# Nine 512-column units of the first experts' down weights fetched ahead, and the final norm's weights fetched later

## The chip, the core and the metric

The kernel runs on one core of a Trainium2 chip. The metric is the device time of one execution in microseconds; lower is better. The core has a matrix engine (TensorE, PE in the rows), VectorE (DVE), ScalarE (ACT), GpSimd (POOL) and SyncE (SP). Weights lie in the chip's main memory and are brought into the core's own memory by 16 DMA engines. A transfer is issued by SP or by POOL; both have a queue of their own, and all transfers share the 16 engines.

## What is computed

One inference step of a decoder layer for 320 tokens (256 of one prompt, 8 x 8 of a running batch) in float32: a mixer of two linear-attention branches, and then a mixture of 32 experts, of which each token takes 4. Cut to what matters here:

```python
x = x + merged @ w_o
h2 = _rms(x, norm2_w)
logits = h2 @ w_router + b_router              # top 4 of 32, softmax over the 4
gu = xblk @ w_gate_up[e] + b_gate_up[e]        # 1024 -> 2048, expert by expert
gate, up = minimum(gu[:, :1024], 7), clip(gu[:, 1024:], -7, 7)
hmid = (up + 1.0) * (gate * sigmoid(1.702 * gate))
y = hmid @ w_down[e] + b_down[e]               # 1024 -> 1024, weighted, added to x
return _rms(x, norm_f_w), states...
```

An expert's weights are 8 MB (gate and up) and 4 MB (down), read once for up to 64 tokens of that expert.

## The kernel before

The program is written engine by engine; the order on each engine is the order of the code, and semaphores hold an engine until others are done. The mixer runs first, to about 375 us; its panels of weights and work tensors lie in `ring`, a memory of 128 partitions x 32768 float32. Then the expert stage uses `ring` as eight places of 4096 columns. A *piece* is what one place holds: 128 partitions x 4096 float32, 2 MB. An expert is six pieces, four of gate and up (chunks 0 to 3) and two of down (chunks 4 and 5). The experts come in fours ("quads", 24 pieces) and in pairs inside a quad: `QUAD_ORDER` lists a pair's four plus four gate/up pieces and then its two plus two down pieces. Piece g of a quad lies in place g mod 8. So pieces 22 and 23 of the first quad are the two down pieces of the fourth expert, at the end of the second pair.

SP issues every piece. `load(g, first)` (L473) starts one transfer that raises `e_full[p]`; TensorE waits for that, uses the piece in 16 matmul instructions of 512 columns, written in pairs by `halves` (`gate_up`, `down_chunk`; the matmuls are those of L701), and raises `e_free[p]`, for which SP waits before it fills the place again. The first eight pieces are loaded during the end of the mixer, as parts of the ring come free: pieces 3, 1, 2, 0, 6, 7 before 334 us and pieces 4 and 5 when the last output projection (`wo11`) is done. Piece 8 comes in two halves. From then on each load waits for its place. The loop `load_quad` does this for the other seven quads.

TensorE's work on a pair is gate/up of its first expert, turning the result, gate/up of the second, then the four down pieces; matmuls that gather tokens and scatter the results of the pair before lie between them.

POOL issues what is small: among it, when the last upward projection (`ua7`) is done, the weights of the second norm (`n2b`, `n2s`) and of the final norm (`nfb`, `nfs`), each as a broadcast of one row to 128 partitions and as two half rows to 64 partitions each (L599 to L604). All six raise `s_late`, which VectorE awaits before `norm_rows` (L1994) writes the normed activations `h2`. The final norm's weights are used at the very end (L2141).

Memory that several tensors share in turn matters here: `hTb` holds the transposed activations of the mixer and the router, later `y_sl` (outputs of a pair) and `GTs` (turned gates); `oABb` holds a branch's output, then `n2b` and `nfb`, one result `hm[1]`, and the selection matrix; `h2b` holds `h2`.

Of the kernel before, what the change touches and what calls it, by code (L numbers as in the profile page):

```python
# [16 lines left out]
ALU = mybir.AluOpType  # L17
# [3 lines left out]
D = 1024  # L21
# [7 lines left out]
TOK = PROMPT + BATCHES * STEPS  # L29
# [94 lines left out]
def build(nc, x_prompt, x_sample, state_gdn, state_gdn_conv, state_gla, norm1_w, w_in, conv_w, a_log, dt_bias,  # L124
# [3 lines left out]
    with ExitStack() as ctx:  # L128
# [3 lines left out]
        def sem(name):  # L132
            return ctx.enter_context(nc.semaphore(name))

        def flat(t, a, shape):

            n = 1
            for k in shape:
                n *= k
            v = t[:, a:a + n]  # L140
            if len(shape) == 1:
                return v
            names = "abcd"[:len(shape)]
            return v.rearrange("p (" + " ".join(names) + ") -> p " + " ".join(names),
                               **dict(zip(names[1:], shape[1:])))
# [138 lines left out]
        y_sl = flat(hTb, 0, (D,))  # L284
        Psel = flat(oABb, 2 * D, (3, 2 * SLOTS))
        Gsel = flat(qkgb, 3 * 512, (3, 2 * SLOTS))
        GTs = flat(hTb, 1792, (TOK,))

        hm = [flat(zgb, 2048, (4, 2, SLOTS)), flat(oABb, 0, (4, 2, SLOTS))]
        gbuf, ubuf, sbuf_ = (flat(qkgb, 512 * i, (4, 2, SLOTS)) for i in range(3))  # L290
# [3 lines left out]
        gate_all = flat(vflat, 3 * NCOL, (3, NCOL))  # L294
        h2 = flat(h2b, 0, (2, D))
        h2s = flat(h2b, 2 * D, (512,))
        xr = flat(h2b, 2 * D + 512, (D,))
        xs = flat(xbuf, 2 * D, (512,))
        bdn = zgb[0:EXPERTS, D:2 * D]
        b_raw = flat(h2b, 3200, (512,))  # L300
        bcol = flat(masks, 0, (4, 128))
        n2b, nfb = oABb[:, 0:D], oABb[:, D:2 * D]
        n2s, nfs = flat(vflat, 1024, (512,)), flat(xbuf, 2 * D + 512, (512,))

        PRE, FMB, DN = (0, 1), (2, 3), (4, 5)
        SC, SC_END = [7, 6, 5, 4, 7], [7, 6, 5, 4, 0]
# [4 lines left out]
        e_full = [sem(f"piece_full{p}") for p in range(PIECES)]  # L311
        e_free = [sem(f"piece_free{p}") for p in range(PIECES)]
        half_free, half_full = sem("first_half_free"), sem("first_half_full")
        pfull = [sem(f"pfull{i}") for i in range(8)]
        pfree = [sem(f"pfree{i}") for i in range(8)]
        s_x = [sem(f"x_in{i}") for i in range(3)]
# [47 lines left out]
        def full(eng, name):  # L364

            b, u = PSUM_USE[name]
            eng.wait_ge(pfull[b], u + 1)
            return bank[b]
# [44 lines left out]
        def expert_chunk(e, c):  # L413

            w, r, i = (w_gate_up, 256 * c, 2) if c < GU else (w_down, 512 * (c - GU), 4)
            rows_of = w[0][bass.ds(e, 1), r:r + 128 * i, :]
            return rows_of.rearrange("e (p i) n -> p (e i n)", i=i)
# [4 lines left out]
        def chunk(p):  # L422
            return ring[:, 4096 * p:4096 * p + 4096]
# [10 lines left out]
        def _(sp):  # L434
# [35 lines left out]
            def load(g, first):  # L470

                p, (e, c) = g % PIECES, QUAD_ORDER[g]
                sp.dma_start(chunk(p), expert_chunk(first + e, c)).then_inc(e_full[p], 16)  # L473
# [6 lines left out]
            sp.wait_ge(out_sem, 16 * 6)  # L480
            load(6, 0)
            load(7, 0)
            full(sp, "wo11")
            load(4, 0)
            load(5, 0)
            e, c = QUAD_ORDER[PIECES]
            sp.wait_ge(half_free, 1)
            sp.dma_start(chunk(0)[:, 0:2048], expert_chunk(e, c)[:, 0:2048]).then_inc(half_full, 16)
            sp.wait_ge(e_free[0], 1)
            sp.dma_start(chunk(0)[:, 2048:4096], expert_chunk(e, c)[:, 2048:4096]).then_inc(e_full[0], 16)  # L490
            for g in range(PIECES + 1, 4 * CHUNKS):
                sp.wait_ge(e_free[g % PIECES], g // PIECES)
                load(g, 0)

            def load_quad(i, first):
                for g in range(4 * CHUNKS):
# [24 lines left out]
        def _(pool):  # L521
# [75 lines left out]

            full(pool, f"ua{KD - 1}")
            pool.dma_start(n2b, norm2_w.to_broadcast([128, D])).then_inc(s_late, 16)  # L599
            pool.dma_start(nfb, norm_f_w.rearrange("(a d) -> a d", a=1).to_broadcast([128, D])).then_inc(s_late, 16)  # L600
            for f in range(2):
                r, c = slice(64 * f, 64 * f + 64), slice(512 * f, 512 * f + 512)
                pool.dma_start(n2s[r, :], norm2_w[:, c].to_broadcast([64, 512])).then_inc(s_late, 16)
                pool.dma_start(nfs[r, :], norm_f_w.rearrange("(a d) -> a d", a=1)[:, c].to_broadcast([64, 512])  # L604
                               ).then_inc(s_late, 16)

            full(pool, "lg1")
            step(pool.memset(y_sl, 0.0), moe_zero)
            step(pool.memset(GTs, 0.0), moe_zero)


        @block.tensor
        def _(pe):
# [84 lines left out]
            def halves(o, lhs, w, start, stop, width=512):  # L698

                for f in range(2):  # L700
                    mm = pe.matmul(o[64 * f:64 * f + 64, 0:width], lhs, w[f] if isinstance(w, list) else  # L701
                                   w[:, width * f:width * f + width], start=start, stop=stop)
                return mm
# [546 lines left out]
                    mm = pe.transpose(bank[FMB[q]][:, 128 * j:128 * j + 128], pre[:, q, j:512:4], ident[:, :])  # L1250
                mm.then_inc(t_full[q], 1)

            def down_chunk(x, e, i, c, start=False):

                p, u = piece(e, c)
                if start:
                    pe.wait_ge(half_full, 16)
                pe.wait_ge(e_full[p], i * (16 * USES) + (16 * u + 16))
                for j in range(4):
                    mm = halves(bank[DN[x]], hm[x][:, j, c - GU, :], chunk(p)[:, D * j:D * j + D], c == GU and j == 0,  # L1260
                                c == CHUNKS - 1 and j == 3)
                mm.then_inc(e_free[p], 1)


# [2 lines left out]
            pe.wait_ge(cnt_ready, 1)  # L1267
            its = pe.value_load(nit[0:1, 0:1], min_val=QUADS, max_val=QUADS * ROUNDS)

            def pair(i, h, start):  # L1270
                n = i * 2 + h

                pe.wait_ge(gtr_done, n + 1)
                pe.wait_ge(xg_done, n * 2 + 2)


                def scatters(part):

                    if part == 0:
                        pe.wait_ge(yt_done, n * 2 + 1)  # L1280
                    if part == 2:
                        pe.wait_ge(acc_done, n * 5 + 1)
                    for j in ((0, 1), (2, 3), (4,))[part]:
                        scatter(j, SC[j])

                def tokens(part):

                    if part == 0:
                        pe.wait_ge(acc_done, n * 5 + 5)
                        pe.wait_ge(p_ready, n + 1)  # L1290
                        sample_tokens(h2s, (7, 6))
                    if part == 1:
                        next_tokens(0, 0)
                        next_tokens(1, 0).then_inc(g_full[7], 1)
                    if part == 2:
                        next_tokens(0, 1)

                gate_up(0, 2 * h, i, None if start else scatters, start)
                for q in range(2):
                    pe.wait_ge(pre_done[q], n * 2 + 1)  # L1300
                    turn_pre(q)
                gate_up(1, 2 * h + 1, i, scatters if start else tokens)
                if not start:
                    next_tokens(1, 1).then_inc(g_full[6], 1)
                for q in range(2):
                    pe.wait_ge(pre_done[q], n * 2 + 2)
                    turn_pre(q)
                pe.wait_ge(acc_done, n * 5 + 4)
                pe.wait_ge(hm_ready, n * 2 + 1)
                for c in range(GU, CHUNKS):  # L1310
                    down_chunk(0, 2 * h, i, c, start and c == GU)
                if not start:
                    pe.wait_ge(gm_ready, n + 1)
                    turn_gates()
                pe.wait_ge(hm_ready, n * 2 + 2)
                down_chunk(1, 2 * h + 1, i, GU)
                if start:
                    for part in range(3):
                        tokens(part)
                    next_tokens(1, 1).then_inc(g_full[6], 1)  # L1320
                    pe.wait_ge(gm_ready, n + 1)
                    turn_gates()
                down_chunk(1, 2 * h + 1, i, GU + 1)

            for h in range(2):
                pair(0, h, h == 0)
            with pe.Fori(1, its) as i:
                for h in range(2):
                    pair(i, h, False)
# [342 lines left out]
        def _(dve):  # L1672
# [318 lines left out]
            def norm_rows(s):  # L1991

                v, w, out = (x_tm[:, s, :], n2b[:, :], h2[:, s, :]) if s < 2 else (xs, n2s, h2s)
                step(STT(out=out, in0=v, scalar=rs[:, 3 + s:4 + s], in1=w, op0=ALU.mult, op1=ALU.mult))  # L1994

            def top4(s):

# [67 lines left out]
            for f in range(2):  # L2065
                dve.wait_ge(xt_full[f], 1)
                step(TTo(xTe[:, 4 * f:4 * f + 4, :], p3(bank[f], 4, 128), last(n2p[:, 4 * f:4 * f + 4], 128), ALU.mult),
                     xg_done)
            dve.wait_ge(s_late, 96)
            for s in range(3):  # L2070
                norm_rows(s)
            for s in range(3):
# [8 lines left out]
            def scattered(n, j, b, i):  # L2081
                dve.wait_ge(sc_full[j], n + 1)
                v = x_tm[:, j // 2, 512 * (j % 2):512 * (j % 2) + 512] if j < 4 else xs
                link(TTo(v, v, bank[b][:, :], ALU.add), acc_done, n * 5 + i)  # L2084
# [49 lines left out]
                    pair(q, hh)  # L2134
            for i, j in enumerate(LAST):
                scattered(its * 2, j, SC_END[j], i + 1)
            for i, s in enumerate((0, 2, 1)):
                dve.wait_ge(fin_act, i + 1)
                step(V.reciprocal(rs[:, s:s + 1], rs[:, s:s + 1]))
                v, w = (x_tm[:, s, :], nfb) if s < 2 else (xs, nfs)  # L2140
                step(STT(out=v, in0=v, scalar=rs[:, s:s + 1], in1=w, op0=ALU.mult, op1=ALU.mult), fin_dve)  # L2141
# [27 lines left out]
```

## Time and profile before

| | |
|---|---|
| time, median of 3 runs | 1313.44 us (1313.15 to 1314.51) |
| the profiled execution: its time, its span | 1314.09 us, 1312.4 us |
| TensorE busy | 1265.6 us, 96% of the span |
| VectorE, ScalarE, GpSimd busy | 425.9, 240.9, 35.7 us |
| moved by DMA | 447.89 MB, mean 341 GB/s |
| of the chain that ended last: TensorE, DMA | 77%, 18% |

The span is from the first to the last instruction; the time of the execution has what lies around it as well. Matmuls are pipelined, so a high busy share of TensorE does not say that it is at its limit.

### The profile page before, as it was taken

To read this page: it belongs to the slowest core of one execution; us is meant where nothing else is said; L and a number is where in the kernel's file an instruction comes from. 1 tells how busy PE (TensorE), PEld (TensorE's weight loads), DVE (VectorE), ACT (ScalarE), POOL (GpSimd) and SP (SyncE) were. 2 spreads that over 40 slices of the span, in tenths; PEclk is the share of its full clock that TensorE was granted. 3 is DMA by queue.
4 is the path that set the end of the run, shared out by engine and by line. 5 is a ranking of instruction groups with operands and counts; after the bars stand their busy time and mean duration, and the time that the engine had idled before them with its cause. 6 is when DMAs were issued, how large, how long until landed. Compare 5 with 4: busy or idle time off the path is not lost.

```text
span 1312.4 us, 16895 instructions
## 1 busy us (share of the span) xinstructions
PE 1265.6 (96%) x6626; PEld 614.9 (47%) x6626; DVE 425.9 (32%) x818; ACT 240.9 (18%) x466; POOL 35.7 (3%) x84
## 2 busy tenths in 40 slices
PE   7999999999999999999999999999999999999996
PEld 6767687667553443443434334343343424343342
DVE  2547674650253132222321222232122223212223
ACT  3464442300220110101111011110101101010103
POOL 6000000010000000000000000000000000000000
PEclk9999999999999999999999999999999999999999
DMA  9632311257869999999999999999999999999994
GB/s 274 197 96 70 97 35 47 90 147 294 335 237 421 420 421 427 428 426 428 429 428 429 427 429 428 427 429 429 428 428 428 429 429 428 428 429 429 428 427 192
DMA packets 62037, 447.89 MB, mean 341 GB/s; under 512 B 7653, under 2 KB 30265, under 8 KB 37292
## 3 DMA queue, kind: packets, MB, share of 16 engines
q1 hardware_dynamic: 59980, 440.34, 81.6%
q0 software_dynamic: 2016, 6.99, 1.8%
q8 instruction: 27, 0.44, 0.1%
q14 instruction: 14, 0.11, 0.0%
HBM read 442.30 MB, written 5.02 MB: 341 GB/s over the span
## 4 chain that ended last, share of the span: by engine, by line
PE 77%; DMA 18%; ACT 2%; DVE 1%; issue 1%; SPq 0%; ACTq 0%; DVEq 0%
PE bank L701 41%; DMA ring<-in_w_gate_up_dram 16%; PE bank L639 15%; PE bank L1225 5%; PE bank L1150 3%; DMA ring<-in_w_down_dram 3%; PE bank L1082 2%; PE bank L1250 2%; PE bank L908 1%; PE bank L715 1%; PE bank L1142 1%; ACT zgb L1615 1%; PE bank L654 1%; PE bank L1218 0%; PE bank L872 0%
## 5 line engine op out<-in xcount | busy, mean ns | idle before, releaser
L701 PE MATMUL bank<-ring,zgb 128*64 128x512 f32 x2560 | 579.1, 597 | 8.6 <-DMA ring<-in_w_gate_up_dram 7.7
L701 PEld LDWEIGHTS bank<-ring,zgb 128*64 128x64 f32 x2560 | 174.9, 137 | 345.4 <-issue 323.3
L639 PE MATMUL bank<-hTb,ring 128*128 128x320 f32 x640 | 180.3, 440 | 1.3 <-DVE hTb L1690 0.8
L2084 DVE TENSOR_TENSOR xbuf<-xbuf,bank 128x512 f32<-128x512 f32 x85 | 58.4, 688 | 294.4 <-PE bank L1225 219.5
L639 PEld LDWEIGHTS bank<-hTb,ring 128*128 128x128 f32 x640 | 121.8, 193 | 55.8 <-issue 8.9
L701 PE MATMUL bank<-ring,oABb 128*64 128x512 f32 x512 | 115.1, 597 | 6.4 <-DMA ring<-in_w_down_dram 6.4
L1615 ACT COPY zgb<-bank 128x512 f32<-128x512 f32 x32 | 18.7, 585 | 552.8 <-PE bank L701 552.8
L2113 DVE COPY zgb<-bank 128x512 f32<-128x512 f32 x32 | 22.1, 692 | 275.3 <-PE bank L701 275.3
L1150 PEld LDWEIGHTS bank<-oABb,h2b 128*128 128x128 f32 x512 | 63.8, 196 | 36.6 <-issue 36.5
L1150 PE MATMUL bank<-oABb,h2b 128*128 128x128 f32 x512 | 72.6, 291 | 0.0
L701 PEld LDWEIGHTS bank<-ring,oABb 128*64 128x64 f32 x512 | 34.7, 137 | 73.6 <-issue 60.0
L1225 PE MATMUL bank<-hTb 128*128 128x512 f32 x136 | 67.2, 618 | 0.0
L2120 DVE TENSOR_TENSOR qkgb<-bank,masks 128x512 f32<-128x512 f32 x64 | 44.3, 692 | 36.0 <-PE bank L1250 31.8
L1625 ACT COPY hTb<-bank 64x512 f32<-64x512 f32 x64 | 37.1, 579 | 92.3 <-PE bank L701 90.3
L1250 PE MATMUL bank<-ident,zgb 128*128 128x128 f32 x256 | 37.6, 290 | 12.2 <-ACT zgb L1615 12.2
L1250 PEld LDWEIGHTS bank<-ident,zgb 128*128 128x128 f32 x256 | 33.3, 208 | 27.2 <-ACT zgb L1615 27.2
L1225 PEld LDWEIGHTS bank<-hTb 128*128 128x128 f32 x136 | 23.1, 189 | 43.5 <-issue 43.5
L639 PE MATMUL bank<-oABb,ring 128*128 128x320 f32 x128 | 35.9, 435 | 0.1
L1619 ACT ACTIVATE qkgb<-qkgb 128x512 f32<-128x512 f32 x32 | 20.2, 630 | 64.6 <-DVE qkgb L2122 64.6
L639 PEld LDWEIGHTS bank<-oABb,ring 128*128 128x128 f32 x128 | 24.1, 190 | 11.9 <-issue 1.3
L1082 PE MATMUL bank<-ring,h2b 128*128 128x512 f32 x64 | 28.8, 598 | 0.0
L2057 DVE TENSOR_TENSOR qkgb<-iota,vTM 128x192 f32<-128x192 f32 x32 | 11.5, 359 | 49.8 <-ACT hTb L1650 47.6
(405 smaller groups left out, 824.6 us busy)
## 6 DMA issues: line engine op xcount, KB each, us to landing
ring<-in_w_gate_up_dram SPq DMA_DIRECT2D x128, 2048.0 KB, 28.1
ring<-in_w_down_dram SPq DMA_DIRECT2D x63, 2048.0 KB, 31.2
ring<-in_w_in_dram SPq DMA_DIRECT2D x22, 1024.0 KB, 5.8
ring<-in_w_o_dram SPq DMA_DIRECT2D x4, 1024.0 KB, 14.1
ring<-in_w_up_b_dram SPq DMA_DIRECT2D x2, 1024.0 KB, 5.1
ring<-in_w_up_a_dram SPq DMA_DIRECT2D x2, 1024.0 KB, 5.1
out_dram<-ring POOLq DMA_DIRECT2D x1, 2048.0 KB, 11.3
ring<-in_w_down_dram SPq DMA_DIRECT2D x2, 1024.0 KB, 6.0
```

The source lines that it names most:

```text
L639: mm = pe.matmul(o[0:m, 0:TOK], w[:, k, c0:c0 + m], rhs[:, k, :], start=(k == 0), stop=(k == kk - 1))
L701: mm = pe.matmul(o[64 * f:64 * f + 64, 0:width], lhs, w[f] if isinstance(w, list) else w[:, width * f:width * f + width], start=start, sto ...
L1082: mm = pe.matmul(o[:, :], merged[:, s, k, :], wo_slot(k // 2)[:, c:c + 512], start=(k == 0), stop=(k == KD - 1))
L1150: mm = pe.matmul(o[:, k, :], h2[:, s, 512 * f + c:512 * f + c + 255:2], Psel[:, s, :], start=False, stop=(s == TILE_ORDER[-1]), skip_group ...
L1225: mm = pe.matmul(bank[b][:, :], GTs[:, TILE_0[s]:TILE_0[s] + 128], y_sl[:, 512 * f:512 * f + 512], start=True, stop=True)
L1250: mm = pe.transpose(bank[FMB[q]][:, 128 * j:128 * j + 128], pre[:, q, j:512:4], ident[:, :])
L1615: link(nc.scalar.copy(pre[:, 0, :], bank[PRE[0]][:, :]), pre_done[0], n * 2 + (x + 1))
L1619: link(A(sbuf_[:, :, :, :], gbuf[:, :, :, :], ACT.Sigmoid, scale=ALPHA), sg_ready, n * 2 + (x + 1))
L1625: ins = nc.scalar.copy(y_sl[SLOTS * x:SLOTS * x + SLOTS, 512 * f:512 * f + 512], bank[DN[x]][64 * f:64 * f + 64, :])
L2084: link(TTo(v, v, bank[b][:, :], ALU.add), acc_done, n * 5 + i)
L2113: link(V.tensor_copy(pre[:, 1, :], bank[PRE[1]][:, :]), pre_done[1], n * 2 + (x + 1))
L2120: inner(TTo(dst[:, :, :, :], src, bias, ALU.add))
```

## The change

Nine units of 128 partitions x 512 columns are no longer brought into the ring with their piece, but into memory of their own. Of piece 23 of the first quad six units: two each to columns 1536 to 2559 of `hTb`, to the upper half of `oABb` and to a part of `h2b` that was named (`xr`) but not used (`aside_last`). Of piece 22 three units: `aside_2` in `xbuf` and `aside_3` in `oABb` and `vTM`, where the second norm's weights were. The loads of pieces 22 and 23 in the first quad bring only the 2560 and 1024 columns that are left. `down_chunk` of the second pair reads the units from where they are. The final norm's weights had two of these places; they are now fetched by POOL after the second pair has used them, with a semaphore of their own, and `GTs` moves from column 1792 to 1024 of `hTb`.

```diff
-        GTs = flat(hTb, 1792, (TOK,))
+        GTs = flat(hTb, 1024, (TOK,))
...
+        aside_last = [flat(hTb, 1536, (D,)), oABb[:, D:2 * D], flat(h2b, 2 * D + 512, (D,))]
+        aside_3 = [oABb[:, 512:D], flat(vflat, 1024, (512,))]
+        aside_2 = flat(xbuf, 2 * D + 512, (512,))
...
             load(7, 0)
+            last_piece, next_last = (expert_chunk(*QUAD_ORDER[4 * CHUNKS - 1 - b]) for b in range(2))
+            full(sp, "bgu")
+            for j in (2, 3):
+                sp.dma_start(aside_last[j - 1], last_piece[:, D * j:D * j + D]).then_inc(aside_last_full, 16)
+            sp.dma_start(aside_2, next_last[:, D * 2 + 512:D * 3]).then_inc(aside_2_full, 16)
             full(sp, "wo11")
             load(4, 0)
             load(5, 0)
+            full(sp, "lg1")
+            sp.dma_start(aside_last[0], last_piece[:, D:2 * D]).then_inc(aside_last_full, 16)
...
-            for g in range(PIECES + 1, 4 * CHUNKS):
+            for g in range(PIECES + 1, 4 * CHUNKS - 2):
                 sp.wait_ge(e_free[g % PIECES], g // PIECES)
                 load(g, 0)
+            for g, part, n in ((4 * CHUNKS - 2, next_last, 2 * D + 512), (4 * CHUNKS - 1, last_piece, D)):
+                p = g % PIECES
+                sp.wait_ge(e_free[p], g // PIECES)
+                sp.dma_start(chunk(p)[:, 0:n], part[:, 0:n]).then_inc(e_full[p], 16)
...
             pool.dma_start(n2b, norm2_w.to_broadcast([128, D])).then_inc(s_late, 16)
-            pool.dma_start(nfb, norm_f_w.rearrange("(a d) -> a d", a=1).to_broadcast([128, D])).then_inc(s_late, 16)
...
             step(pool.memset(GTs, 0.0), moe_zero)
+            pool.wait_ge(h2_ready, 1)
+            e, c = QUAD_ORDER[4 * CHUNKS - 2]
+            for f in range(2):
+                a = 3 * D + 512 * f
+                pool.dma_start(aside_3[f], expert_chunk(e, c)[:, a:a + 512]).then_inc(aside_3_full, 16)
+            p, u = piece(*QUAD_ORDER[4 * CHUNKS - 1])
+            pool.wait_ge(e_free[p], u + 1)
+            pool.dma_start(nfb, norm_f_w.rearrange("(a d) -> a d", a=1).to_broadcast([128, D])).then_inc(s_fin, 16)
...
+                if aside == GU:
+                    pe.wait_ge(aside_2_full, 16)
+                    pe.wait_ge(aside_3_full, 32)
+                if aside == GU + 1:
+                    pe.wait_ge(aside_last_full, 48)
                 for j in range(4):
+                    w = chunk(p)[:, D * j:D * j + D]
+                    if aside == GU and j >= 2:
+                        w = [w[:, 0:512], aside_2] if j == 2 else aside_3
+                    if aside == GU + 1 and j >= 1:
+                        w = aside_last[j - 1]
...
-            dve.wait_ge(s_late, 96)
+            dve.wait_ge(s_late, 48)
...
+            dve.wait_ge(s_fin, 48)
```

How this moves instructions, at three places.

SP, from pieces 6 and 7 of the first quad to the first half of piece 8, before:

```order
L473 DMA ring<-in_w_gate_up_dram 128x4096 [waits outputs]
L473 DMA ring<-in_w_gate_up_dram 128x4096
L473 DMA ring<-in_w_gate_up_dram 128x4096 [waits pfull7]
L473 DMA ring<-in_w_gate_up_dram 128x4096
L488 DMA ring<-in_w_down_dram 128x2048 [waits first_half_free]
```

and now:

```order
L479 DMA ring<-in_w_gate_up_dram 128x4096 [waits outputs]
L479 DMA ring<-in_w_gate_up_dram 128x4096
L492 DMA oABb<-in_w_down_dram 128x1024 [waits pfull7]
L492 DMA h2b<-in_w_down_dram 128x1024
L493 DMA xbuf<-in_w_down_dram 128x512
L479 DMA ring<-in_w_gate_up_dram 128x4096 [waits pfull7]
L479 DMA ring<-in_w_gate_up_dram 128x4096
L498 DMA hTb<-in_w_down_dram 128x1024 [waits pfull5]
L501 DMA ring<-in_w_down_dram 128x2048 [waits first_half_free]
```

Three transfers (five units) stand ahead of pieces 4 and 5, behind a wait for a bank of TensorE's results (`bgu`), and one (two units) behind them, with a wait for another (`lg1`).

SP at the end of the first quad, pieces 20 to 23 and the branch into the loop, before:

```order
L473 DMA ring<-in_w_down_dram 128x4096 [waits piece_free4]
L473 DMA ring<-in_w_down_dram 128x4096 [waits piece_free5]
L473 DMA ring<-in_w_down_dram 128x4096 [waits piece_free6]
L473 DMA ring<-in_w_down_dram 128x4096 [waits piece_free7]
L500 UNCONDITIONAL_BRANCH
```

and now:

```order
L479 DMA ring<-in_w_down_dram 128x4096 [waits piece_free4]
L479 DMA ring<-in_w_down_dram 128x4096 [waits piece_free5]
L510 DMA ring<-in_w_down_dram 128x2560 [waits piece_free6]
L510 DMA ring<-in_w_down_dram 128x1024 [waits piece_free7]
L517 UNCONDITIONAL_BRANCH
```

The last two loads are shorter by three and six units; the waits are as before.

POOL, from the norm weights to the end of its program, before:

```order
L599 DMA oABb<-in_norm_w_dram 128x1024 [waits pfull3]
L600 DMA oABb<-in_norm_f_w_dram 128x1024
L603 DMA vTM<-in_norm_w_dram 64x512
L604 DMA xbuf<-in_norm_f_w_dram 64x512
L603 DMA vTM<-in_norm_w_dram 64x512
L604 DMA xbuf<-in_norm_f_w_dram 64x512
L608 MEMSET hTb 128x1024 [waits pfull5]
L609 MEMSET hTb 128x320 [waits moe_zero]
```

and now:

```order
L616 DMA oABb<-in_norm_w_dram 128x1024 [waits pfull3]
L619 DMA vTM<-in_norm_w_dram 64x512 x2
L622 MEMSET hTb 128x1024 [waits pfull5]
L623 MEMSET hTb 128x320 [waits moe_zero]
L628 DMA oABb<-in_w_down_dram 128x512 [waits h2_ready,moe_zero]
L628 DMA vTM<-in_w_down_dram 128x512
L631 DMA oABb<-in_norm_f_w_dram 128x1024 [waits piece_free7]
L634 DMA xbuf<-in_norm_f_w_dram 64x512 x2
```

The final norm's three broadcasts now stand last, behind the wait for piece 23 to be used, and two units of piece 22 ahead of them, behind VectorE's `h2`.

## Rows read from the trace of the kernel before

**Rows 1.** Stretches: busy time by engine, then PEclk, DMA share, GB/s.

```profile
520.00:640.00 120.00, 118.57 (x596) 48.49 (x596) 28.97 (x51) 13.09 (x24) 0.00 (x0) 1.00 1.01 428
880.00:1000.00 120.00, 116.29 (x567) 45.46 (x563) 29.86 (x54) 14.68 (x27) 0.00 (x0) 1.00 1.01 428
```

**Rows 2.** TensorE's waits, first from 384 to 880 us, then from 880 to 1296.

```profile
PE bank L1250 <- ACT zgb L1615: 7.2, 10, 0.7
...
PE bank L701 <- DMA ring<-in_w_gate_up_dram: 7.7, 6, 1.3
PE bank L701 <- DMA ring<-in_w_down_dram: 6.4, 7, 1.1
```

**Rows 3.** SP's loads into the ring: issues, and us from issue to landing.

```profile
L473 SPq DMA_DIRECT2D ring<-in_w_down_dram x1: 328/328/328, 458.8 to 458.8; - x1
DMA to landing us min/median/max: 11.8/11.8/11.8
...
L473 SPq DMA_DIRECT2D ring<-in_w_gate_up_dram x4: 333/333/358, 464.6 to 479.7; - x4
DMA to landing us min/median/max: 10.3/10.7/11.1
...
L473 SPq DMA_DIRECT2D ring<-in_w_gate_up_dram x1: 333/333/333, 485.3 to 485.3; - x1
DMA to landing us min/median/max: 9.7/9.7/9.7
...
L473 SPq DMA_DIRECT2D ring<-in_w_gate_up_dram x1: 333/333/333, 541.4 to 541.4; - x1
DMA to landing us min/median/max: 12.5/12.5/12.5
...
L473 SPq DMA_DIRECT2D ring<-in_w_down_dram x1: 333/333/333, 1259.8 to 1259.8; - x1
DMA to landing us min/median/max: 34.5/34.5/34.5
```

**Rows 4.** The same, where the queue was empty: 1 MB, 2 MB twice, 1 MB.

```profile
L463 SPq DMA_DIRECT2D ring<-in_w_up_a_dram x1: 368/368/368, 277.2 to 277.2; - x1
DMA to landing us min/median/max: 5.0/5.0/5.0
...
L473 SPq DMA_DIRECT2D ring<-in_w_gate_up_dram x2: 328/380/432, 373.0 to 373.4; - x2
DMA to landing us min/median/max: 7.8/10.1/12.4
...
L488 SPq DMA_DIRECT2D ring<-in_w_down_dram x1: 328/328/328, 385.7 to 385.7; - x1
DMA to landing us min/median/max: 5.5/5.5/5.5
```

**Rows 5.** Stretches around the start of the expert stage.

```profile
332.00:364.00 32.00, 32.00 (x146) 15.67 (x142) 8.73 (x30) 9.51 (x22) 2.47 (x5) 1.00 0.98 376
364.00:372.00 8.00, 8.00 (x28) 4.31 (x28) 2.35 (x8) 3.09 (x6) 0.00 (x0) 1.00 0.02 6
374.00:385.00 11.00, 9.50 (x77) 7.90 (x78) 7.44 (x23) 5.17 (x10) 1.33 (x2) 1.00 0.97 381
385.00:388.00 3.00, 3.00 (x16) 1.21 (x14) 2.82 (x6) 0.65 (x2) 0.00 (x0) 1.00 0.45 109
```

**Rows 6.** The chain at the bias transposes; POOL's timeline at the third logits.

```profile
345.51 0.12 PE bank L1164 x2
...
376.69 0.96 POOL L608 MEMSET hTb<- 128x1024 f32 x1 [42.23 <-PE bank L1103]
```

**Rows 7.** Timeline: VectorE's last row of h2; TensorE's pieces 22 and 23.

```profile
386.32 0.75 DVE L1994 SCALAR_TENSOR_TENSOR h2b<-xbuf,rs,vTM 128x512 f32<-128x512 f32 x1
...
489.08 7.09 PE L701 MATMUL bank<-ring,oABb 128*64 128x512 f32 x32
```

**Rows 8.** The page's DMA queue of POOL: packets, MB, share of the span.

```profile
q0 software_dynamic: 2016, 6.99, 1.8%
```

More of the change, by code:

```diff
@@ L296, in build @@
         h2s = flat(h2b, 2 * D, (512,))
-        xr = flat(h2b, 2 * D + 512, (D,))
         xs = flat(xbuf, 2 * D, (512,))
@@ L313, in build @@
         half_free, half_full = sem("first_half_free"), sem("first_half_full")
+        aside_last_full, aside_2_full, aside_3_full, s_fin = (sem(n) for n in (
+            "aside_last_piece", "aside_third_block", "aside_fourth_block", "final_weights_in"))
         pfull = [sem(f"pfull{i}") for i in range(8)]
@@ L603, in _ @@
                 pool.dma_start(n2s[r, :], norm2_w[:, c].to_broadcast([64, 512])).then_inc(s_late, 16)
-                pool.dma_start(nfs[r, :], norm_f_w.rearrange("(a d) -> a d", a=1)[:, c].to_broadcast([64, 512])
-                               ).then_inc(s_late, 16)
             full(pool, "lg1")
@@ L609, in _ @@
             step(pool.memset(GTs, 0.0), moe_zero)
+            pool.wait_ge(h2_ready, 1)
[6 more added lines that the diff above has]
+            pool.dma_start(nfb, norm_f_w.rearrange("(a d) -> a d", a=1).to_broadcast([128, D])).then_inc(s_fin, 16)
+            for f in range(2):
+                r, c = slice(64 * f, 64 * f + 64), slice(512 * f, 512 * f + 512)
+                pool.dma_start(nfs[r, :], norm_f_w.rearrange("(a d) -> a d", a=1)[:, c].to_broadcast([64, 512])
+                               ).then_inc(s_fin, 16)
         @block.tensor
@@ L1251, in turn_pre, with down_chunk @@
                 mm.then_inc(t_full[q], 1)
-            def down_chunk(x, e, i, c, start=False):
+            def down_chunk(x, e, i, c, start=False, aside=None):
                 p, u = piece(e, c)
@@ L1258, in down_chunk @@
                 pe.wait_ge(e_full[p], i * (16 * USES) + (16 * u + 16))
-                for j in range(4):
-                    mm = halves(bank[DN[x]], hm[x][:, j, c - GU, :], chunk(p)[:, D * j:D * j + D], c == GU and j == 0,
-                                c == CHUNKS - 1 and j == 3)
+                if aside == GU:
[3 more added lines that the diff above has]
+                    pe.wait_ge(aside_last_full, 48)
+                for j in range(4):
+                    w = chunk(p)[:, D * j:D * j + D]
[3 more added lines that the diff above has]
+                        w = aside_last[j - 1]
+                    mm = halves(bank[DN[x]], hm[x][:, j, c - GU, :], w, c == GU and j == 0, c == CHUNKS - 1 and j == 3)
                 mm.then_inc(e_free[p], 1)
@@ L1268, in _, with pair @@
             its = pe.value_load(nit[0:1, 0:1], min_val=QUADS, max_val=QUADS * ROUNDS)
-            def pair(i, h, start):
+            def pair(i, h, start, second=False):
                 n = i * 2 + h
@@ L1315, in pair @@
                 pe.wait_ge(hm_ready, n * 2 + 2)
-                down_chunk(1, 2 * h + 1, i, GU)
+                down_chunk(1, 2 * h + 1, i, GU, aside=GU if second else None)
                 if start:
@@ L1322, in pair @@
                     turn_gates()
-                down_chunk(1, 2 * h + 1, i, GU + 1)
+                down_chunk(1, 2 * h + 1, i, GU + 1, aside=GU + 1 if second else None)
             for h in range(2):
-                pair(0, h, h == 0)
+                pair(0, h, h == 0, h == 1)
             with pe.Fori(1, its) as i:
@@ L1993, in norm_rows @@
                 v, w, out = (x_tm[:, s, :], n2b[:, :], h2[:, s, :]) if s < 2 else (xs, n2s, h2s)
-                step(STT(out=out, in0=v, scalar=rs[:, 3 + s:4 + s], in1=w, op0=ALU.mult, op1=ALU.mult))
+                step(STT(out=out, in0=v, scalar=rs[:, 3 + s:4 + s], in1=w, op0=ALU.mult, op1=ALU.mult),
+                     h2_ready if s == 2 else None)
             def top4(s):
```

## The prediction

> **What bounds the kernel now.** I read the stretches first. From 520 us on the DMA engines are full and stay so: 428 GB/s in each [rows 1]. TensorE is busy 118.57 of 120 us between 520 and 640 but only 116.29 between 880 and 1000. The waits say why: up to 880 us TensorE waits for ScalarE, and for no transfer; the waits for weights in the ring all come after that [rows 2]. So the expert stage has two halves: at first TensorE sets the pace with a ring full of weights, later the weights do, and in both the queue of transfers is busy. The single loads show how near to empty that queue is. A load is issued when TensorE frees a piece, and takes about 11 us to land around 460 us, 9.7 us at 485.3 us, 12.5 us at 541.4 us and 34.5 us at the end [rows 3]. From the load at 485.3 us (lands 495.0) to the last one at 1259.8 us (lands 1294.3) there are 163 pieces: 799.3 us / 163 = 4.90 us for a piece of 2.097 MB. TensorE needs 541.4 - 485.3 = 56.1 us for a pair of experts, which is twelve pieces, and the transfers 12 x 4.90 = 58.8 us. The queue behind the ring therefore grows by 2.7 us with each pair, and it is shortest at the start of the second four experts.
>
> What a load costs when nothing is ahead of it I take from the two loads at 373.0 and 373.4 us, which meet an empty queue (6 GB/s in the 8 us before, [rows 5]): the first lands after 7.8 us, the second 5.0 us later [rows 4]. Of the 7.8 us, 4.9 are the transfer and 2.9 the start and the end. So the load that landed in 9.7 us had 9.7 - 7.8 = **1.9 us of queue ahead of it**, and no more.
>
> **The change, part by part.**
> *Nine units taken out of the stream.* A unit is 128 x 512 x 4 bytes, an eighth of a piece, 0.61 us. Nine are 5.5 us. If the queue stayed full, the last piece would land 5.5 us earlier.
>
> *Seven of them go to idle time.* Five are issued by SP when the transposes of the expert biases are done, at 345.6 us, and two when the third logits are, at 376.7 us [rows 6]. The first five join a queue that empties at about 363 us, with 8 us of nothing behind it (6 GB/s). The last two, 1.2 us, come behind the two loads of 373 us into a gap where 109 GB/s flow [rows 5]. SP is held by nothing new: its next issue is at 373 us in the one case, at 385.7 us in the other [rows 4]. Cost nothing; without the gaps it would be their 4.3 us.
>
> *Two come from POOL's queue* after VectorE's last row of normed activations, at 387.1 us [rows 7]. By then the stream has begun again, so these 1.2 us are only moved, not taken out. It makes no difference, as the next step shows.
>
> *What the stream can give.* In the changed kernel pieces 22 and 23 bring 5/8 and 2/8. Piece 23 landed at 458.8 + 11.8 = 470.6 us before [rows 3]; now at 470.6 - 5.5 = 465.1, or 466.3 with POOL's two units in the stream. Piece 24 is issued when TensorE frees its place. TensorE does not wait for transfers here, so that time stands: 464.6 us, and the data cannot end before 464.6 + 2.9 + 4.9 = 472.4. The queue runs dry: 2.4 us of the gain (1.2 with POOL's units) are idle time. Then pieces follow at 4.9: 477.3; 482.2; 487.1. The load of 485.3 us cannot begin to count before 488.2 and lands at **493.1 instead of 495.0**. This is the same 1.9 us, reached from the other side. Every later load has more queue before it, so 1.9 us is what stays of 5.5, whatever was fetched ahead.
>
> *The final norm weights move into the stream.* One broadcast of 128 rows of 4 KB and two of 64 rows of 2 KB, 0.786 MB, three units' bytes, now wait for piece 23 to be used up, which TensorE has done at 496.2 us [rows 7]. That is just past the dry spot: the queue is full from there to the end and each of their microseconds comes out at the end. Where they stood before, they took time that nobody waited for. Their price: by bytes 3 x 0.61 = 1.84 us. By the rows it is more. In 332 to 364 us (376 GB/s, 12.0 MB) five pieces of the first quad and six broadcasts (these three and three equal ones for the second norm, 1.57 MB) took 0.98 x 32 = 31.4 us of the engines. Five pieces are 24.5, the start of a burst is 0.97 x 11 - 9.8 = 0.9 by the two loads at 374 us [rows 5]; 6.0 us are left, 3.0 for half. POOL's whole queue moved 6.99 MB in 1.8% of the span, 23.6 us [rows 8], which makes 2.65 us for 0.786 MB. I take **2.8 us**, between these two; the bounds are 1.84 and 3.45 (with no start).
>
> *The rest.* Three more waits on TensorE for data that landed long before, fewer waits on VectorE, GTs at another address: nothing of size hangs on them, since each is met long before it is reached (the units land some 90 us before TensorE comes to piece 22).
>
> **Sum:** -1.9 + 2.8 = +0.9 us. On the profiled execution's span of 1312.4 us that is 1313.3; that execution took 1314.09 us, 0.65 above the median of 1313.44. On the median: **1314.3 us**.
>
> Bounds of the overhead in the 1.9: the 1 MB load at 277.2 us landed in 5.0 us, the one at 385.7 in 5.5 [rows 4], less 2.45 of transfer 2.55 or 3.05: a slack of 2.25 or 1.75 us. The change then lies between 1.84 - 2.25 = -0.4 and 3.45 - 1.75 = +1.7 us; with half the spread of the runs shown (0.7) that is 1312.3 to 1315.8.
>
> The Trainium skill ("DMA: Bandwidth & Descriptors", section "Anatomy of one DMA") gives a transfer a fixed 2.0 us and the rest by bytes at 436 GB/s: an estimate of 6.8 us for a piece that meets an empty queue, where the trace shows 7.8. By that the slack would be 2.9 us and the sum -0.1 us, 1313.3. The skill states it for transfers that GpSimd issues; the measured load decides.
>
> **The rivals.**
> *A: the queue does not run dry, and the gain arrives.* It takes loads issued from 464.6 us on that start without the 2.9 us, or a TensorE that frees pieces earlier. Then -5.5 + 2.8 = -2.7 us, 1310.7 us (1309.8 if the norm weights cost their bytes only). For it: 428 GB/s look like a bound that any byte less must ease. Against it: TensorE waits for no transfer before 880 us. 13%. Halfway cases, -0.5 to -2.5 us: 8%.
>
> *B: slower by more than the measurement sees.* The broadcasts of the final norm weights cost more in a full stream than I allow. If the three of the second norm ran at full rate in 332 to 364 us, the whole loss there is that of these three: 31.4 - 24.5 - 1.84 = 5.1 us, and the sum is +3.2: 1316.6 us. It decides from 4.5 us on. Against it: both sets have the same shapes and went through the same queue at the same time. 7%.
>
> *C: the transfers are hidden at both ends*, the norm weights too, because the queue still has holes at 497 us: -1.9 us, 1311.5. By the chain above the last hole is at 488 us. It is among the halfway cases.
>
> **How the numbers follow.** The forecast has 72%. A measurement of this kernel can tell about 0.2%, 2.6 us, from no change; the forecast and the halfway cases lie within: same 80%, faster 13% (A), slower 7% (B). The range reaches from 1311.0, which takes in most of the halfway cases, to 1315.8, the forecast's upper bound; left out are A and B.
>
> **What would show it.** In the changed kernel's trace: transfers in the idle stretch after 363 us; the load of piece 24 still issued near 464.6 us, and landing in about 7.8 us instead of 11; gaps in the transfers between 465 and 488 us; the load near 485 us about 1.9 us earlier; then, within some 10 us of 497, landing later again by nearly 3 us; the last piece within 1 us of where it was. The forecast is wrong if loads at 465 to 485 us land in 6 us or less, if TensorE frees pieces at other times than before, or if the landings do not fall back after 497 us.

## The result, and the profile after

The changed kernel takes 1317.6 us (median of 20 runs, 1316.18 to 1318.89); the one before, beside it, 1313.77 us. The ratio is 1.0024, 95% interval [1.0018, 1.003]: **3.2 us slower** (2.4 to 3.9; the medians differ by 3.8, and I go by the ratio), where 0.9 us was forecast, in a range that ended 2.4 us above the old median. The profiled execution took 1317.56 us, its span is 1315.8 us.

The stretches after, in the columns of [rows 1] and [rows 5], and TensorE's waits from 880 to 1300 us, as in [rows 2]:

```profile
364.00:372.00 8.00, 8.00 (x27) 4.08 (x26) 2.35 (x8) 2.91 (x8) 0.00 (x0) 1.00 0.11 40
463.00:466.00 3.00, 3.00 (x24) 1.33 (x22) 2.05 (x4) 0.24 (x1) 0.00 (x0) 1.00 0.24 97
466.00:468.00 2.00, 2.00 (x16) 0.90 (x16) 0.00 (x0) 0.00 (x0) 0.00 (x0) 1.00 0.77 172
520.00:640.00 120.00, 118.57 (x597) 48.24 (x594) 29.86 (x53) 13.09 (x24) 0.00 (x0) 1.00 1.01 428
880.00:1000.00 120.00, 114.43 (x557) 44.91 (x555) 28.42 (x50) 13.37 (x25) 0.00 (x0) 1.00 1.01 428
...
PE bank L727 <- DMA ring<-in_w_gate_up_dram: 9.0, 7, 1.3
PE bank L727 <- DMA ring<-in_w_down_dram: 7.2, 8, 1.0
```

The new hole is the second row: 97 GB/s between 463 and 466 us, and 172 in the two us behind it, where the kernel before moved 426 and 401. From 520 us on the stream moves the same 428 GB/s; TensorE waits a little longer for weights after 880 us.

SP's loads after, as in [rows 3] (first half of piece 8; piece 23, now two units; pieces 24 to 27; 28; 32; the last):

```profile
L501 SPq DMA_DIRECT2D ring<-in_w_down_dram x1: 327/327/327, 386.7 to 386.7; - x1
...
L510 SPq DMA_DIRECT2D ring<-in_w_down_dram x1: 327/327/327, 459.8 to 459.8; - x1
DMA to landing us min/median/max: 5.6/5.6/5.6
...
L479 SPq DMA_DIRECT2D ring<-in_w_gate_up_dram x4: 332/333/357, 465.5 to 480.6; - x4
DMA to landing us min/median/max: 8.9/9.5/9.9
...
L479 SPq DMA_DIRECT2D ring<-in_w_gate_up_dram x1: 333/333/333, 486.3 to 486.3; - x1
DMA to landing us min/median/max: 9.1/9.1/9.1
...
L479 SPq DMA_DIRECT2D ring<-in_w_down_dram x1: 333/333/333, 500.7 to 500.7; - x1
DMA to landing us min/median/max: 18.4/18.4/18.4
...
L479 SPq DMA_DIRECT2D ring<-in_w_down_dram x1: 333/333/333, 1263.3 to 1263.3; - x1
DMA to landing us min/median/max: 34.6/34.6/34.6
```

Piece 23 lands at 465.4 us (before 470.6), just before the load of piece 24 is issued, so the queue is empty then: this is the dry spot of what follows. Piece 28 lands at 495.4 (before 495.0), piece 32 at 519.1 (before 514.7, see below), the last at 1297.9 (before 1294.3).

**The start differs, and not by the change.** All of this lies 1 us late: the first half of piece 8 is issued at 386.7 us, before at 385.7 [rows 4]. At 190 us the changed kernel's TensorE is 0.7 us ahead of the other's, and from 205 us to the expert stage 1.0 us behind, which is before anything that the change moves. The mean granted clock of TensorE (as a share of its upper level of 2.4 GHz; the lower is 1.2) differs there. It fell while the engine ran the mixer's many small matmuls, 39.5 of 40 us busy, before and after:

```profile
180.00:220.00 40.00, 39.52 (x540) 30.16 (x538) 22.12 (x44) 8.58 (x18) 0.00 (x0) 0.96 0.01 2
```

```profile
180.00:220.00 40.00, 39.51 (x521) 29.44 (x518) 21.45 (x42) 8.58 (x18) 0.00 (x0) 0.91 0.01 2
```

The first row is of the kernel before, the second of the changed one. In the profiles below that issue lies between 385.2 and 389.6 us, whatever the kernel. So besides the time I give for each profile its **stage time**: from the issue of the first half of piece 8 to the landing of the last piece. Before it is 1294.3 - 385.7 = 908.6 us, after 1297.9 - 386.7 = 911.2: 2.6 us more. A stage time is of one profile; the times are of several runs.

POOL's timeline after:

```profile
388.59 0.58 POOL L628 DMA_DIRECT2D oABb<-in_w_down_dram  x1 [9.55 <-DVE h2b L2029]
497.44 0.54 POOL L631 DMA_DIRECT2D oABb<-in_norm_f_w_dram  x1 [107.73 <-PE bank L727]
```

The two units and the three broadcasts come where they were expected, 1 to 1.5 us late.

### The profile page after: what moved, and what is told of

Its sections match the earlier page's. It is cut to its first block, busy times and chain, and to the rows that moved or that the text cites. A ratio compares the mean times of both kernels' runs of the same rounds, so it can differ in the third digit from the quotient of the medians.

```text
span 1315.8 us, 16903 instructions
## 1 busy us (share of the span) xinstructions
PE 1267.4 (96%) x6626; PEld 615.2 (47%) x6626; DVE 425.8 (32%) x818; ACT 240.9 (18%) x466; POOL 36.6 (3%) x86
## 4 chain that ended last, share of the span: by engine, by line
PE 75%; DMA 21%; ACT 1%; DVE 1%; issue 1%; SPq 0%; ACTq 0%; DVEq 0%
PE bank L727 39%; DMA ring<-in_w_gate_up_dram 18%; PE bank L665 16%; PE bank L1251 5%; DMA ring<-in_w_down_dram 3%; PE bank L1176 3%; PE bank L1108 2%; PE bank L1276 2%; PE bank L934 1%; PE bank L741 1%; PE bank L1168 1%; ACT zgb L1650 1%; PE bank L680 1%; PE bank L898 0%; PE bank L1129 0%
## 5 line engine op out<-in xcount | busy, mean ns | idle before, releaser
L727 PE MATMUL bank<-ring,oABb 128*64 128x512 f32 x494 | 112.1, 597 | 7.2 <-DMA ring<-in_w_down_dram 7.2
```

## The experiments

All times are ratios of runs beside runs of the kernel before, in us of its 1313.8.

| | time against before, 95% | stage time |
|---|---|---|
| the change | +3.2 (+2.4 to +3.9) | 911.2 (+2.6) |
| e1 norm weights late, no units ahead | +3.5 (+1.8 to +5.3) | 911.6 (+3.0) |
| e2 units ahead, norm weights not loaded | -0.7 (-2.1 to +0.8) | 908.2 (-0.4) |
| e3 units ahead, norm weights behind the last piece | +1.8 (+0.5 to +3.2) | 909.8 (+1.2) |
| e4 as e3, units of the second four experts | -3.3 (-4.6 to -2.0) | 903.5 (-5.1) |
| e5 as e1, norm weights by SP | +3.8 (+2.1 to +5.6) | 912.1 (+3.5) |
| e6 as e1, plain rows | +3.9 (+2.5 to +5.4) | 911.2 (+2.6) |
| e7 as e1, near 834 us | +3.3 (+1.8 to +4.7) | 911.2 (+2.6) |
| e8 as e2, loads written out | 1313.3 us, one run | 908.3 (-0.3) |
| e9 as e4, norm weights when the stream is over | -5.1 (-7.0 to -3.4) | 902.8 (-5.8) |
| e10 two whole pieces out, nothing ahead | -0.4 (-1.7 to +0.9) | 908.3 (-0.3) |

**e1: the norm weights alone.**

```diff
 # kernel before; pieces 22 and 23 come whole
-            pool.dma_start(nfb, ...).then_inc(s_late, 16)       # and nfs, both halves
...
+            pool.wait_ge(e_free[p], u + 1)                      # piece 23 used
+            pool.dma_start(nfb, ...).then_inc(s_fin, 16)        # and nfs, both halves
```

> Half of the change alone: the final norm's three broadcasts go where the change puts them (POOL, after piece 23 is used), and all pieces come into the ring whole, as before. Theory P (the broadcasts' price was mis-sized: from 495 to 519 us the changed kernel's landings fall back from 0.4 to 4.4 us behind the old ones): slower by about 4.0 us, 0.30%. Theory Q (the price is the 2.8 us forecast, and the rest of the loss comes from the dry queue and its restarts): slower by 2.8 us, 0.21%. Theory R (the loss comes from a later start of the expert stage, 386.7 instead of 385.7 us, and not from the broadcasts): less than 1.9 us.

The whole loss is there without any unit fetched ahead: +3.5 us, stage +3.0. In its profile, pieces 28 and 32:

```profile
L474 SPq DMA_DIRECT2D ring<-in_w_gate_up_dram x1: 333/333/333, 486.3 to 486.3; - x1
DMA to landing us min/median/max: 9.3/9.3/9.3
...
L474 SPq DMA_DIRECT2D ring<-in_w_down_dram x1: 332/332/332, 500.8 to 500.8; - x1
DMA to landing us min/median/max: 18.3/18.3/18.3
```

Between these landings lie 519.1 - 495.6 = 23.5 us. Before, piece 32 was this:

```profile
L473 SPq DMA_DIRECT2D ring<-in_w_down_dram x1: 333/333/333, 499.8 to 499.8; - x1
DMA to landing us min/median/max: 14.9/14.9/14.9
```

which is 514.7 - 495.0 = 19.7. The fall back at the spot is 3.8 us, of which 3.0 are left at the end. R falls by the stage time, which leaves the start out; P and Q are too near each other for the time to tell, and the stage time is nearer to Q.

**e2: the units alone.**

```diff
 # changed kernel
-            pool.dma_start(nfb, ...)                            # and nfs: not loaded
-            dve.wait_ge(s_fin, 48)
```

> The changed kernel without the three broadcasts of the final norm's weights: they are not loaded at all, and the last multiplication takes what lies in their places (this leaves out part of the computation). What is left is the gain of the nine units. Theory P: the changed kernel's time less 4.0 us, that is 0.5 to 1 us faster than before, because the queue still runs dry near 465 us. Theory Q: less 2.8 us, about 0.4 us slower than before. If the nine units gave all their bytes: 5.5 us faster than before, 0.42%.

-0.7 us, stage -0.4: of the 5.5 us that were fetched ahead, or the 1.9 that were forecast to stay, almost nothing is left in the stage. (The interval of the time reaches to -2.1 and would hold the 1.9; e10 below takes out more.) The time is what theory P named; the interval holds Q's, too. Its pieces 24 to 27, and 28:

```profile
L479 SPq DMA_DIRECT2D ring<-in_w_gate_up_dram x4: 332/333/357, 465.2 to 480.3; - x4
DMA to landing us min/median/max: 8.6/9.3/9.4
...
L479 SPq DMA_DIRECT2D ring<-in_w_gate_up_dram x1: 333/333/333, 486.0 to 486.0; - x1
DMA to landing us min/median/max: 10.4/10.4/10.4
```

The load into the empty queue takes 8.6 us and not 7.8, and the four behind it take longer than that; piece 28 needs 10.4 where it needed 9.7 before.

**e3: the norm weights behind the last piece.**

```diff
 # changed kernel, SP, behind the loops over all pieces
+            sp.dma_start(nfb, ...).then_inc(s_fin, 16)          # and nfs; none by POOL
```

> The changed kernel with the final norm's broadcasts issued by SP behind its last piece, so that they come when the stream is over and before VectorE wants them some 10 us later. If the place in the stream is what costs: the time of the kernel without them, to 0.3 us. If their 0.786 MB cost wherever they are: the changed kernel's time.

It lies between the two expectations: +1.8 us. The last piece itself came later, with the rows of the norm weights issued right behind it:

```profile
L479 SPq DMA_DIRECT2D ring<-in_w_down_dram x1: 333/333/333, 1262.3 to 1262.3; - x1
DMA to landing us min/median/max: 35.8/35.8/35.8
```

that is 1.2 us more than 34.6. It is all of the stage's +1.2: against the start of the stage, the piece before it landed 0.2 us earlier than in the kernel before. The norm weights had landed at 1299.9 us, before VectorE wanted them at 1309.0; it waited for TensorE there.

**e10: more taken out of the same place.**

```diff
 # kernel before, loads of pieces 22 and 23 of the first four experts
-                load(g, 0)
+                sp.dma_start(chunk(p)[:, 0:8], expert_chunk(e, c)[:, 0:8]).then_inc(e_full[p], 16)
```

> The kernel before, but of pieces 22 and 23 of the first four experts only 8 of 4096 columns are loaded, and nothing is fetched ahead; the norm weights stay early. (The two down pieces of the fourth expert then hold what lay in the ring, which leaves out part of the computation.) It takes 16 units, 9.8 us, out of the stream at the place of the change's nine. Theory F (floor: a load that TensorE's pace releases into an empty or nearly empty queue needs 9 to 10 us there, not the 7.8 of the load at 373 us, so that the load near 485 us, 9.7 us before, had next to nothing ahead of it): it lands in 9 to 10.4 us, at most 0.7 us earlier against the start of the stage, and the time is 0.2 to 1 us below before. Theory G (the 1.9 us of queue are there, and the changed kernel lost them otherwise): 1.9 us earlier and faster. If bytes alone count: 9.8 us faster.

```profile
464.00:470.00 6.00, 6.00 (x42) 2.86 (x42) 3.62 (x6) 0.63 (x1) 0.00 (x0) 1.00 0.23 44
...
L473 SPq DMA_DIRECT2D ring<-in_w_gate_up_dram x1: 358/358/358, 468.4 to 468.4; - x1
DMA to landing us min/median/max: 9.1/9.1/9.1
...
L473 SPq DMA_DIRECT2D ring<-in_w_gate_up_dram x1: 333/333/333, 489.2 to 489.2; - x1
DMA to landing us min/median/max: 9.7/9.7/9.7
```

4.2 MB less in the stream, the DMA engines nearly idle from 464 to 470 us, and piece 28 lands 9.7 us after its issue, to the tenth as before [rows 3]. The time is the same. What theory F forecast came; G falls, and with it the forecast's 1.9 us.

F's reason, that a load has next to nothing ahead of it there, does not hold. Piece 27 landed 4.8 us after the issue of piece 28 in the kernel before, and 4.6 us after it in e10: work stood ahead of it in both. What the dry spot did to the loads behind it is shown by the 25 us in which pieces 24 to 28 come, first in the kernel before, then in the changed one, then in e10:

```profile
466.00:491.00 25.00, 25.00 (x133) 11.15 (x131) 5.79 (x12) 3.97 (x7) 0.00 (x0) 1.00 1.00 417
```

```profile
466.00:491.00 25.00, 25.00 (x137) 11.33 (x137) 5.20 (x10) 3.15 (x6) 0.00 (x0) 1.00 0.96 368
```

```profile
469.00:494.00 25.00, 25.00 (x136) 11.32 (x135) 5.31 (x10) 3.25 (x6) 0.00 (x0) 1.00 0.99 368
```

After the dry spot the DMA engines are busy 96 and 99% of the time, and yet they move 368 GB/s where it was 417. That is 1.2 MB less in 25 us, 2.9 us of a stream of 428 GB/s. So the emptied queue cost twice: idle time, 2.3 of the 3 us from 463 to 466 in the changed kernel, and slower loads behind it, which the forecast had not counted. Together that is 5.2 of the 5.5 us fetched ahead. Why the transfers take longer there is not shown.

**e8: is it the way of issue?**

```diff
 # e2, SP
+            for g in range(4 * CHUNKS):                          # second four experts, written out
+                sp.wait_ge(e_free[g % PIECES], USES + g // PIECES)
+                load(g, 4)
-            with sp.Fori(1, QUADS) as i:
+            with sp.Fori(2, QUADS) as i:
```

> The changed kernel without the norm weights' broadcasts (they are not loaded, which leaves out part of the computation), and with SP's loads of the second four experts written out instead of issued from the loop with an address in a register. If the way of issue makes the floor high, the loads at 465 to 486 us land in 7.6 to 7.9 us as the one at 373 us; if not, in 8.6 to 10.4 us, as in the kernel with the loop.

```profile
L479 SPq DMA_DIRECT2D ring<-in_w_gate_up_dram x1: 328/328/328, 463.9 to 463.9; - x1
DMA to landing us min/median/max: 8.9/8.9/8.9
```

It is not: 8.9 us, and 9.7 us for the load at 484.7 us.

**e5, e6, e7: what makes the norm weights' price.** Three edits of e1: SP issues them between pieces 31 and 32 (e5); POOL issues as many bytes into the same places from plain rows of another weight (e6); POOL waits for the last piece of the fourth four experts (e7).

```diff
 # e5, SP between pieces 31 and 32, and none by POOL
+  sp.dma_start(nfb, ...).then_inc(s_fin, 16)                     # and nfs
 # e6
-  pool.dma_start(nfb, norm_f_w....to_broadcast([128, D]))
+  pool.dma_start(nfb, w_o[0][0:128, :])                          # and plain rows for nfs
 # e7
-  pool.wait_ge(e_free[p], u + 1)
+  pool.wait_ge(e_free[p], 3 * USES + u + 1)
```

> The final norm's broadcasts alone, late as in the change, but issued by SP between pieces 31 and 32 in place of POOL (the second four experts' loads are written out for that). In the kernel with POOL's late broadcasts alone the landings fell back by 3.8 us between pieces 28 and 32. If POOL's queue makes the price: about 1.8 us, the bytes. If the broadcasts themselves do: 3.5 to 4 us again, and 0.27% slower than before.

> POOL's three late transfers alone, with the same sizes and places, but each row of them read from a row of its own of another weight instead of one row 128 or 64 times (the final norm's weights are not loaded, which leaves out part of the computation). If reading one row again and again makes the price: the fall back is near the 1.84 us of the bytes, and the time about 1.8 us above before. If the queue or the size of the rows (4 and 2 KB beside 16 KB) does: 3.5 to 4 us as with the broadcasts.

> POOL's late broadcasts alone, but behind the last piece of the fourth four experts instead of the first, near 830 us, where a load has over 20 us of queue ahead of it instead of 4. If the price of 3.8 us has to do with the nearly empty queue, it shrinks to the 2.65 to 3.0 us forecast. If it is that of the broadcasts in a full stream: 3.5 to 4 us there too.

None brings the price down to the 1.84 us of the bytes: stage +3.5, +2.6 and +2.6. So neither POOL's queue nor the reading of one row again makes it. Between the landings around it e5 lost 3.1 us and e6 3.3 (e1 3.8). In e7 POOL issues them at 833.6 us, and pieces 96 and 100 land at 829.5 and 852.0 us:

```profile
L474 SPq DMA_DIRECT2D ring<-in_w_gate_up_dram x1: 332/332/332, 801.4 to 801.4; - x1
DMA to landing us min/median/max: 28.1/28.1/28.1
...
L474 SPq DMA_DIRECT2D ring<-in_w_gate_up_dram x1: 332/332/332, 822.2 to 822.2; - x1
DMA to landing us min/median/max: 29.8/29.8/29.8
```

which is 22.5 us apart, in the kernel before 848.9 - 829.3 = 19.6: 2.9 us. That is within what e7 expected of a long queue, but not far from the 3.1 and 3.3 us of e5 and e6 in the nearly empty one. So the length of the queue explains 1 us at most.

What the price is made of shows in the DMA queues from 500 to 515 us (transfers, MB, share of 16 engines), first in e1, then in the kernel before:

```profile
q1 hardware_dynamic: 338, 4.98, 86.6%
q0 software_dynamic: 240, 0.79, 14.5%
```

```profile
q1 hardware_dynamic: 441, 6.44, 100.6%
```

POOL's own transfers take 14.5% of 15 us, 2.2 us, where their bytes would make 1.84. The pieces beside them take 13.0 us for 4.98 MB; at the pace of the kernel before, 15.1 us for 6.44 MB, they would take 11.7. So 1.3 of the 3.5 us is the pieces' transfers, which take longer beside the small ones. Whether the size of the rows, 4 and 2 KB beside 16, does that was not tried by itself.

**e4 and e9: units from pieces that meet a long queue.**

```diff
 # e4: e3 with the units of the second four experts (SP's loads of those written out, the last two cut)
-            last_piece, next_last = (expert_chunk(*QUAD_ORDER[...]) for b in range(2))
+            last_piece, next_last = (expert_chunk(4 + e, c) ...)
...
-            for h in range(2):
-                pair(0, h, h == 0, h == 1)
-            with pe.Fori(1, its) as i:
+            for h in range(2):
+                pair(0, h, h == 0)
+            for h in range(2):
+                pair(1, h, False, h == 1)
+            with pe.Fori(2, its) as i:
 # e9: e4, SP, ahead of the norm weights
+            sp.wait_ge(e_free[6], its * USES)
```

> As the one with the norm weights at the end, but the nine units are those of pieces 22 and 23 of the second four experts, loaded near 575 us, where a load has some 10 us of queue ahead of it instead of 2. The first pass through the loop is written out for that. Theory: the queue no longer runs dry, so the seven units that come in idle time count whole, 4.3 us, and the two of POOL's little: 4.3 us faster than before, 0.33% (up to 5.5). If the gain is lost for another reason than the dry queue, it is no faster than the kernel with the units of the first four.

> The nine units of the second four experts, and the final norm's weights issued by SP only when the last but one piece is used up, so that they no longer lie behind the last piece in the queue. In the version that issued them right behind it the last piece landed after 35.1 us, with the units of the first four experts after 35.8, instead of 34.6. Expected: 0.5 to 1.2 us less than that version, 4 to 4.5 us faster than before (0.31 to 0.34%). If the norm weights come too late for the last products, VectorE waits for them and it is no faster than that version.

The nine units of the second four experts, taken out some 112 us later, are worth 3.3 us with the norm weights right behind the last piece, and 5.1 us (ratio 0.9961 [0.9947, 0.9974]) with the norm weights after the stream. The two intervals overlap; by the stage times, 5.1 and 5.8 us, the place of the norm weights makes 0.7. Both stage times are above the 4.3 us expected (the timed 3.3 us has it in its interval), so POOL's two units seem to count as well; that was not tried by itself. In the profile of e9, the load 24 pieces after piece 28, the last, and the stretch behind the place where the units are left out:

```profile
L479 SPq DMA_DIRECT2D ring<-in_w_gate_up_dram x1: 333/333/333, 601.1 to 601.1; - x1
DMA to landing us min/median/max: 9.4/9.4/9.4
...
L479 SPq DMA_DIRECT2D ring<-in_w_down_dram x1: 333/333/333, 1257.6 to 1257.6; - x1
DMA to landing us min/median/max: 34.6/34.6/34.6
...
580.00:605.00 25.00, 25.00 (x143) 11.83 (x143) 5.24 (x10) 2.39 (x4) 0.00 (x0) 1.00 1.01 426
```

Here too a load comes down to 9.4 us, but the queue does not run dry (426 GB/s), and the load gains 16.5 - 9.4 = 7.1 us, of which 5.8 are left at the end (1.3 of the 7.1 is one late landing, piece 45, in the profile of the kernel before; the stage started 3.7 us later in this one). So it was the dry queue that took the gain from the units of the first four experts. The same load in the kernel before:

```profile
L473 SPq DMA_DIRECT2D ring<-in_w_gate_up_dram x1: 332/332/332, 597.5 to 597.5; - x1
DMA to landing us min/median/max: 16.5/16.5/16.5
```

e4 and e9 are the versions that beat both kernels; the first four experts' pieces come whole in them.

## Why the prediction was wrong

**The mechanism was right in part.** TensorE's pace sets when the early loads are issued; the queue runs dry (97 GB/s at 463 to 466 us); 5.5 us of bytes out of the stream are not 5.5 us of time; and the norm weights, moved into a full stream from a time in which nobody waited for them, cost what nobody had paid before. Rival A, the gain that arrives, is refuted by e2 and e10; rival C too, since the norm weights are paid in full in e1.

**The step that failed is "9.7 - 7.8 = 1.9 us of queue ahead of it".** The 7.8 us was the first of two loads issued 0.4 us apart. It is no measure of what a load costs at TensorE's pace once the queue has run dry: that is 8.6 to 9.1 us for the first one and 9.1 to 10.4 us for the fifth (after, e2, e8, e10). The forecast let the loads behind the dry spot follow each other at 4.9 us as in a full stream; they moved 368 GB/s in place of 417. So whatever queue stood ahead of the load at 485.3 us, emptying it gave nothing back. The term -1.9 us measures -0.4 in the stage and -0.7 (-2.1 to +0.8) in the time; e10 gives the same for 16 units. The bounds of the overhead (2.55 to 3.05 us) were taken from loads of 1 MB elsewhere, and so missed it as well.

**The price of the norm weights, 2.8 us, was about right:** 3.0 in e1's stage time, 2.6 to 3.5 in its variants, 3.5 (1.8 to 5.3) in e1's time. The bounds held the stage times but for e5's, just above the upper one of 3.45. At the spot itself e1 lost 3.8 us, and its variants 2.9 to 3.3. The rows behind the 2.8 did not show that the pieces' transfers take longer beside the small ones.

**The sum** was +0.9 and is -0.4 (e2) + 3.0 (e1) = +2.6 us, which is the stage time's difference; the timed 3.2 us has that in its interval. So 1.5 us of the miss is the slack, and 0.2 the price. The profiled execution's 1.0 us more is the later start.

**Of what would show it**: the five units cost nothing, but not by the idle stretch after 363 us alone. It took 0.3 of their 1.31 MB (40 GB/s from 364 to 372 us, before 6); the rest moved ahead of it, in the time that the final norm's weights had left free. The last of the five landed at 366.8 us; before, the last piece of that burst landed at 366.0. The issue that I dated 345.6 us came at 354: the row in [rows 6] is the matmul for a sum of squares, and not the transposes of the biases. Piece 24's load landed in 8.9 us, not 7.8; the load near 485 us was 0.6 us earlier against the start of the stage, not 1.9, which is the sign of the failed step.

**Rival B** named the right side, and even the 3.2 us, by luck: its broadcasts at 5.1 us are not what the runs show (3.0 in e1's stage), and it kept the 1.9 us of gain, which did not come.

## What to carry to other kernels

A transfer fetched ahead saves time only if the queue it is taken from is long enough at that place not to run dry. Where the consumer's pace releases the loads, look for the load that lands fastest over the whole stream: there is the least to take. Do not count on the difference to a load from a burst elsewhere; after a dry spot the loads were slower than that, and two whole pieces taken out (e10) told it in one run. Whether fewer units, too few to empty the queue, would have kept their gain was not tried. And count what had to move away to make room: here 0.786 MB moved into the full stream cost more than 2.36 MB fetched ahead gave; as many bytes taken from a later, longer queue, with the small loads put where the stream has ended, gave 5.1 us.

## What the runs showed of the hardware that was not expected

Behind a dry spot the loads moved 368 GB/s for 25 us with the DMA engines busy 96 to 99%, where the unbroken stream moved 417. A 2 MB load that meets an idle queue landed after 8.6 to 9.1 us when the next one follows 4.7 us later (after, e2, e3, e8, e10), and after 7.6 to 7.9 us, in all twelve profiles, when a second is issued within 0.4 us. It is not the address in a register (e8) that makes the difference. The trace's single records narrow it down: 16 records of 4 bytes close a load, and 15 of them came within 7.4 us of the issue in both cases; where the load was alone, the last one came 0.9 to 1.3 us after those. Why is not settled.

0.786 MB in rows of 4 and 2 KB took 2.9 to 3.8 us of a full stream, 1.84 by bytes, from either queue and from one row or from many; in e1 2.2 us were their own transfers and 1.3 longer ones of the pieces beside them. And three small loads queued behind the last piece delayed it by 0.5 to 1.2 us (e4, e3).
